# Rotary scores over 128 rows with zeroed key halves, in a one-core hybrid decoder step

## The chip, the cores and the metric

The kernel runs on one core of a Trainium2 chip. The metric is the device time of one execution in microseconds (us). The engines are TensorE (PE; its weight loads are shown as PEld), VectorE (DVE), ScalarE (ACT), GpSimd (POOL) and SyncE (SP), which issues most DMAs.

## The reference, cut to what matters

The program is one step of a two-layer decoder trunk for 512 prompt tokens and 8 samples of 8 new tokens each. The first layer is a convolution mixer with an MLP. The second is multi-head latent attention with 8 heads; its scores are a part over channels plus a rotary part over 64 channels, and all heads share one rotary key.

```python
def latent_scores(q_lat, q_rope, c, kr):
    s = jnp.einsum('bqhc,bkc->bhqk', q_lat, c, preferred_element_type=jnp.float32)
    s = s + jnp.einsum('bqhr,bkr->bhqk', q_rope, kr, preferred_element_type=jnp.float32)
    return s * SM_SCALE
```

For the prompt the scores are causal over 512 keys, in four blocks of 128 queries. For a sample they run over 2048 cached keys and its own 8 new keys. Softmax, values, the output projection, an MLP and a gate follow. All data are float32.

## The kernel before, in words

Each engine runs one program written out by hand; semaphores tie them together.

The rotary queries lie in `QR`: 128 rows by 4 pairs of heads, the even head of a pair in rows 0 to 63 and the odd one in rows 64 to 127. The rotary key lies in `KR` twice, in both halves of the rows, 512 columns for the prompt and 64 for the samples. DVE turns `KR` first (`rotate`, semaphore `rope_step` at 4 when done), and each pair of `QR` later. PE also transposes `KR` and the latent to write them out (`turn_kv`, semaphore `kv_turned`, five blocks).

The prompt's attention goes head by head. A head has four blocks (0 to 3) with 128, 256, 384 and 512 keys. `head_scores` makes a block by two products into one bank: L2895 over the 128 channels, and L2896 over the 64 rows of the head's half of `QR` and `KR`. Each is issued by the compiler as two matmuls of float32. Then DVE masks (L2206), finds the maximum (L2209) and scales it (L2211); ACT takes the exponential with its sum (L1275, and a read of the accumulator); DVE inverts the sum (L2217) and normalises (L2220); PE turns the block (`head_turn`, L2905); ACT copies the turned block (L1286); when a head's four blocks are turned, PE multiplies by the values (`head_out`, L2915) and ACT and DVE split the output in two (L1294, L2225). PE's order for head `hd` is: block 0; turn of block 3 of the head before; block 1; output of the head before; keys of the next head (`head_keys`, L2410 to L2412); turn 0; block 2; a transpose of weights (`head_uk`, L2872); turn 1; for odd heads half of the next pair's values (`pair_values`); block 3; the samples' latent queries (`head_latent`, L2881); for odd heads the other half of the values; turn 2. DVE's order is: top 0, copies of the values (L2186), top 1, norm 0, norm 1, top 2, a copy (L2194), norm 2, the split of the output of the head before (L2225), top 3, a copy (L2198), norm 3, where top is mask, maximum and scale. The first block waits for the last rotations.

POOL makes the low parts of the weights (`lo_next`, L1415 and L1417) in the order of their use. Ahead of the attention it copies the samples' new latent (L1635) and then splits eight parts of the query weights, eight parts of `kvh` (keys and values, two parts to a pair of heads) and four parts of the output weights.

The samples' attention loops over 8 sequences. Per sequence DVE gathers the new keys `NK`, `NKR` and the queries `QS`, `QSR` (`gather`). `QSR` has two planes of 128 rows: plane 0 holds the rotary queries in rows 0 to 63, plane 1 in rows 64 to 127, the other rows are zero (L2366). `new_keys` scores the new keys: four products L3000 over 128 rows and one, L3001, over 64 rows, each two matmuls, then transposes (L3003). Page by page PE transposes keys (L2970), scores (L3012) and multiplies by values (L3046).

Of the kernel before, what the change touches and what calls it, by code (L numbers as in the profile page):

```python
# [33 lines left out]
P = 128  # L34
D = 1024
KT = D // P
TP, TS = 512, 64
T = TP + TS
H = T // 2
NS, TQ = 8, 8  # L40
# [19 lines left out]
NH, DN, DR, DV = 8, 128, 64, 128  # L60
# [29 lines left out]
RAW0, DENSE0, UNIT0, UNITS = {}, {}, {}, {}  # L90
# [35 lines left out]
PART0, PART_AT = [], []  # L126
# [135 lines left out]
def decoder_step(nc, io):  # L262
    with ExitStack() as ctx:
# [3 lines left out]
        def sem(name):  # L267
            return ctx.enter_context(nc.semaphore(name))
# [21 lines left out]
        S = sb("S", [P, 8064])  # L290
# [14 lines left out]

        QR = S[:, 0:2304].rearrange("p (j t) -> p j t", j=4)
        KR = S[:, 2304:2880]
        QLAT = S[:, 2880:4928].rearrange("p (c q) -> p c q", c=4)
        CS = S[:, 4928:5184].rearrange("p (c t) -> p c t", c=4)
        QRS = S[:, 5184:5696]  # L310
# [20 lines left out]
        hi_done, lo_done, pe_read_raw = sem("hi_done"), sem("lo_done"), sem("pe_read_raw")  # L331
# [68 lines left out]
        rope_in, rot_done, rope_step = sem("rope_in"), sem("rot_done"), sem("rope_step")  # L400
        kv_turned, kv_staged, kv_out, cs_done = sem("kv_turned"), sem("kv_staged"), sem("kv_out"), sem("cs_done")
# [7 lines left out]
        def up_n(h, m):  # L409
# [12 lines left out]
        OUTS = 5  # L422
        MERGES = 5

        kvt_done, kvt_used = sem("kvt_done"), sem("kvt_used")
        v_mm, v_used, uk_mm, uk_used, ql_mm, ql_used = (sem("v_mm"), sem("v_used"), sem("uk_mm"), sem("uk_used"),
                                                        sem("ql_mm"), sem("ql_used"))
        s_mm, s_masked, s_max, s_exp, s_rec, p_ready = (sem("s_mm"), sem("s_masked"), sem("s_max"), sem("s_exp"),
# [2 lines left out]
        table_in, page_mm, key_a, key_v, score_mm, new_in = (  # L431
            sem("table_in"), sem("page_mm"), sem("key_a"), sem("key_v"), sem("score_mm"), sem("new_in"))
# [6 lines left out]
        dve_step, dup_set, seen, qsr_zero = sem("dve_step"), sem("dup_set"), sem("seen"), sem("qsr_zero")  # L439
# [192 lines left out]

        STAGES, GATHER = ("sq", "acc"), ("R2", "root")
        scratch = flat["acc"]
        NK, NKR = scratch[:, 0:32].rearrange("p (c t) -> p c t", c=4), scratch[0:DR, 32:40]
        SN, PN = scratch[0:64, 64:72], scratch[0:64, 72:80]

        TOP, ALPHA, PSUMS = (scratch[:, 80 + 8 * k:88 + 8 * k] for k in range(3))
# [10 lines left out]
        def col(t, j):  # L649
            return t[:, j:j + 1]  # L650
# [756 lines left out]
        def _(pool):  # L1407
# [17 lines left out]
            def lo_next(n=1):  # L1425

                for w in range(part[0], min(part[0] + n, len(PART_AT))):
                    lo_part(w)
                part[0] += n
# [203 lines left out]
            lo_next(2)  # L1633
            pool.wait_ge(ck_val, 8)
            nc.gpsimd.tensor_copy(CS[:, :, :], CK[:, :, TP:T]).then_inc(cs_done, 1)  # L1635
            lo_next(8)
            lo_next(8)
            lo_next(4)
            after_mixer("y1")
            mlp(1)  # L1640

# [2 lines left out]
        def _(dve):  # L1644
# [622 lines left out]
            def gather(i):  # L2267

                dve.wait_ge(new_nat, i + 1)
                nc.vector.tensor_copy(NK, CS[:, :, bass.ds(TQ * i, TQ)]).then_inc(new_in, 1)  # L2270
                nc.vector.tensor_copy(NKR, KR[0:DR, bass.ds(TP + TQ * i, TQ)]).then_inc(new_in, 1)
                nc.vector.tensor_copy(QS, QLAT[:, :, bass.ds(64 * i, 64)]).then_inc(new_in, 1)
                for r in range(2):
                    rows = slice(DR * r, DR * r + DR)
                    nc.vector.tensor_copy(QSR[rows, r, :], QRS[rows, bass.ds(64 * i, 64)]).then_inc(new_in, 1)
# [88 lines left out]
                    new_top(i + 1)  # L2364

            nc.vector.memset(QSR, 0.0).then_inc(qsr_zero, 1)  # L2366
            nc.vector.memset(col(TOP, 4), NEG).then_inc(qsr_zero, 1)
            nc.vector.memset(col(PSUMS, 4), 0.0).then_inc(qsr_zero, 1)
            for r in range(2):
                nc.vector.tensor_copy(SWAP[:, 64 * r:64 * r + 64], ident[:, 64 - 64 * r:128 - 64 * r]).then_inc(fixed, 1)  # L2370
            nc.vector.tensor_tensor(TWICE, ident[:, 0:64], ident[:, 64:128], ALU.add).then_inc(fixed, 1)
            dve.wait_ge(qsr_zero, 3)
            dve.wait_ge(fixed, 3)
            gather(0)
            for c in KEY_V:
# [30 lines left out]
        def _(pe):  # L2406
# [478 lines left out]
            def head_scores(hd, qb):  # L2885
                n, w = 4 * hd + qb, (qb + 1) * P
                if qb == 0:
                    pe.wait_ge(kvt_used, hd + 1)
                    pe.wait_ge(rope_step, 4 * (hd // 2) + 8)
                if n >= 2:  # L2890
                    pe.wait_ge(s_exp, n - 1)
                r0 = DR * (hd % 2)
                q = slice(qb * P, (qb + 1) * P)
                dst = bank[4 + n % 2][:, 0:w]
                nc.tensor.matmul(dst, Y[:, hd, q], kT[:, 0:w], start=True, stop=False)  # L2895
                nc.tensor.matmul(dst, QR[r0:r0 + DR, hd // 2, q], KR[r0:r0 + DR, 0:w], start=False, stop=True)\  # L2896
                    .then_inc(s_mm, 1)

            def head_turn(hd, qb):
# [94 lines left out]
            def new_keys(i):  # L2994

                pe.wait_ge(new_in, 5 + 5 * i)
                pe.wait_ge(key_a, 6 + 12 * i)
                dst = bank[3][0:64, 256:264]
                for c in range(4):
                    nc.tensor.matmul(dst, QS[:, c, :], NK[:, c, :], start=c == 0, stop=False)  # L3000
                nc.tensor.matmul(dst, QSR[0:DR, 0, :], NKR, start=False, stop=True).then_inc(new_mm, 1)  # L3001
                for c in range(4):
                    ins = nc.tensor.transpose(bank[4][0:TQ, c * P:(c + 1) * P], NK[:, c, :], ident[:, :])  # L3003
                ins.then_inc(new_nat, 1)
# [181 lines left out]
```

## Time and profile before

| | |
|---|---|
| median of 3 runs | 1830.64 us (1829.95 to 1830.91) |
| span of the profiled execution | 1823.9 us |
| median less span, what lies around it | 6.7 us |
| PE busy | 1744.9 us, 96% |
| DVE, ACT, POOL busy | 912.8, 739.3, 964.8 us |
| mean granted clock of PE | 0.989 |

The runs are timed as a whole; the profile is one execution, told from its first to its last instruction. Matmuls on PE overlap, so what one of them costs is the distance from its start to the start of the next, and not its duration. "L2896" is line 2896 of the kernel. A duration in the timeline is that of a group of like instructions.

### The profile page before, as it was taken

The numbers are of one execution on the slowest core, as the hardware profiler recorded it, in microseconds if no ns is written. First come the engines' busy times: TensorE is split into PE (matmuls) and PEld (weight loads), VectorE is DVE, ScalarE is ACT, GpSimd is POOL, SyncE is SP. The second block draws the span as 40 slices with busy tenths as digits, with TensorE's granted clock in tenths as the row PEclk, the third lists the DMA queues.
The fourth block names the chain that finished last, engine by engine and source line by source line (L and its number), as shares of the span: only waits on it lengthen the run. The fifth ranks groups of instructions, "written<-read, shape, count | busy, mean of one in ns | idle before, by whom it ended". The sixth has DMA issues, their size and how long they took to land.

```text
span 1823.9 us, 33581 instructions
## 1 busy us (share of the span) xinstructions
PE 1744.9 (96%) x12402; PEld 1576.2 (86%) x12402; DVE 912.8 (50%) x2227; ACT 739.3 (41%) x1463; POOL 964.8 (53%) x792
## 2 busy tenths in 40 slices
PE   7998899999999999899999899999989999999998
PEld 6997799998899999899766566666989999999988
DVE  5897799944313646672444444444262222222283
ACT  5565444454444444542233333333343222222342
POOL 4994799977799984753210000002655445555652
PEclk9998999999999999999999999999999999999999
DMA  7321354444355540333002155556412222222201
GB/s 205 106 86 56 125 177 162 163 152 139 116 162 163 167 154 15 119 70 121 4 0 79 47 163 155 156 155 200 146 55 85 69 92 92 91 70 69 93 24 53
DMA packets 183947, 198.58 MB, mean 109 GB/s; under 512 B 33065, under 2 KB 138115, under 8 KB 183826
## 3 DMA queue, kind: packets, MB, share of 16 engines
q1 hardware_dynamic: 179726, 194.28, 34.2%
q10 hardware_dynamic: 4100, 2.68, 0.5%
q8 instruction: 76, 1.25, 0.3%
q14 instruction: 45, 0.37, 0.1%
HBM read 192.14 MB, written 4.79 MB: 108 GB/s over the span
## 4 chain that ended last, share of the span: by engine, by line
PE 75%; POOL 11%; DVE 9%; issue 2%; ACT 2%; DMA 0%; SPq 0%; POOLq 0%; ACTq 0%; DVEq 0%
PE bank L2410 19%; PE bank L2411 19%; PE bank L2412 19%; PE bank L3012 4%; POOL WL L1417 4%; PE bank L2970 3%; PE bank L3046 3%; POOL WL L1415 2%; POOL acc L1442 1%; PE bank L2915 1%; POOL R L1481 1%; POOL root L1481 1%; DVE bank L1689 1%; DVE AL L1661 1%; PE bank L2896 1%
## 5 line engine op out<-in xcount | busy, mean ns | idle before, releaser
L1417 POOL TENSOR_TENSOR WL<-RAW,WH 128x1024 fp32r<-128x1024 f32 (+3 forms) x279 | 574.2, 2065 | 258.9 <-ACT WH L732 257.3
L2410 PE MATMUL bank<-AH,WH 128*128 128x288 f32 x2080 | 626.3, 301 | 30.6 <-DVE AL L1661 14.0
L2411 PE MATMUL bank<-AL,WH 128*128 128x288 f32 x2080 | 617.0, 297 | 0.0
L2412 PE MATMUL bank<-AH,WL 128*128 128x288 f32 x2080 | 616.7, 296 | 0.0
L2410 PEld LDWEIGHTS bank<-AH,WH 128*128 128x128 f32 x2080 | 394.7, 190 | 42.2 <-DVE AL L1661 16.7
L732 ACT ACTIVATE WH<-RAW 128x1024 fp32r<-128x1024 f32 (+1 forms) x281 | 292.0, 1045 | 265.0 <-PE bank L2412 264.6
L2411 PEld LDWEIGHTS bank<-AL,WH 128*128 128x128 f32 x2080 | 394.8, 190 | 0.7
L2412 PEld LDWEIGHTS bank<-AH,WL 128*128 128x128 f32 x2080 | 394.5, 190 | 0.0
L2410 PE MATMUL bank<-BH,WH 128*128 128x288 f32 (+1 forms) x1120 | 336.9, 301 | 13.8 <-DVE S L1710 4.1
L1415 POOL TENSOR_TENSOR WL<-RAW,WH 128x256 fp32r<-128x256 f32 (+2 forms) x135 | 119.2, 904 | 419.2 <-ACT WH L732 419.2
L2412 PE MATMUL bank<-BH,WL 128*128 128x288 f32 (+1 forms) x1120 | 333.5, 298 | 0.0
L2411 PE MATMUL bank<-BL,WH 128*128 128x288 f32 (+1 forms) x1120 | 333.5, 298 | 0.0
L2410 PEld LDWEIGHTS bank<-BH,WH 128*128 128x128 f32 x1120 | 210.5, 188 | 19.4 <-issue 15.5
L2412 PEld LDWEIGHTS bank<-BH,WL 128*128 128x128 f32 x1120 | 210.6, 188 | 1.4
L2411 PEld LDWEIGHTS bank<-BL,WH 128*128 128x128 f32 x1120 | 210.7, 188 | 1.3
L1786 DVE SCALAR_TENSOR_TENSOR bank<-S,taps,bank 128x224 f32<-128x224 f32 x464 | 135.6, 375 | 0.0
L1987 DVE TENSOR_TENSOR prod<-R,bank 128x288 f32<-128x288 f32 x64 | 29.0, 454 | 176.3 <-ACT R L1082 100.5
L1996 DVE TENSOR_TENSOR Y<-Y,bank 128x288 f32<-128x288 f32 x112 | 50.7, 453 | 110.9 <-PE bank L2412 110.8
L1442 POOL TENSOR_TENSOR acc<-acc,sq 128x288 f32<-128x288 f32 x97 | 78.4, 814 | 31.6 <-ACT sq L750 26.9
L1590 POOL TENSOR_TENSOR BL<-prod,BH 128x288 fp32r<-128x288 f32 x64 | 51.4, 809 | 67.1 <-ACT BH L1086 67.1
L3012 PE MATMUL bank<-Y,prod 128*64 128x256 f32 x640 | 76.1, 384 | 0.4 <-ACT Y L1322 0.4
L1874 DVE TENSOR_TENSOR Y<-Y,bank 128x288 f32<-128x288 f32 x112 | 50.2, 452 | 49.0 <-PE bank L2412 49.0
(294 smaller groups left out, 2130.7 us busy)
## 6 DMA issues: line engine op xcount, KB each, us to landing
RAW<-in_w_up SPq DMA_DIRECT2D x48, 1024.0 KB, 5.4
RAW<-in_w_down SPq DMA_DIRECT2D x48, 1024.0 KB, 5.1
RAW<-in_cache_kv_latent SPq DMA_DIRECT2D x128, 256.0 KB, 2.8
RAW<-in_conv_pw SPq DMA_DIRECT2D x16, 512.0 KB, 7.3
RAW<-in_conv_pw SPq DMA_DIRECT2D x8, 1024.0 KB, 5.1
RAW<-in_ple_gate SPq DMA_DIRECT2D x8, 1024.0 KB, 5.1
RAW<-in_cache_k_rope SPq DMA_DIRECT2D x128, 32.0 KB, 2.8
RAW<-in_w_o SPq DMA_DIRECT2D x4, 1024.0 KB, 6.1
```

What stands on the lines that cost most here:

```text
L732: nc.scalar.activation(split_part(WH, d, q), raw_part(d, q), ACT.Copy).then_inc(hi_done, 1)
L1415: nc.gpsimd.tensor_tensor(dst[:, 0:a], src[:, 0:a], hi[:, 0:a], ALU.subtract)
L1417: nc.gpsimd.tensor_tensor(dst, src, hi, ALU.subtract).then_inc(lo_done, 1)
L1442: nc.gpsimd.tensor_tensor(dst, dst, src, ALU.add).then_inc(acc_done, 1)
L1590: nc.gpsimd.tensor_tensor(half(BL, m, h), prod[:, n % 2, :], half(BH, m, h).bitcast(F32), ALU.subtract).then_inc(u_lo, 1)
L1786: nc.vector.scalar_tensor_tensor(out=run if c < CW - 1 else out, in0=src, scalar=w, in1=run, op0=ALU.mult, op1=ALU.add).then_inc(conv_late, 1)
L2410: nc.tensor.matmul(out, wh, xh, start=first, stop=False)
L2411: nc.tensor.matmul(out, wh, xl, start=False, stop=False)
L2412: return nc.tensor.matmul(out, wl, xh, start=False, stop=last)
L2970: ins = nc.tensor.transpose(bank[4 + c][:, q * P:(q + 1) * P], src[:, q * CL + c * P:q * CL + (c + 1) * P], ident[:, :])
L3012: ins = nc.tensor.matmul(bank[2][64 * g:64 * g + 64, 0:256], q, k, start=c == 0, stop=c == 4)
L3046: ins = nc.tensor.matmul(dst[g], SPT[:, k, 64 * g:64 * g + 64], src[:, b * CL:(b + 1) * CL], start=k == 0 and (j > 0 or g == 1), stop=k == 1)
```

## The change: what it does

The rotary products run over all 128 rows. `QR[:, pair, q]`, with both heads of a pair, is multiplied by a key whose half for the other head is zero. `KRZ` holds two such keys: for odd heads `KR` itself with rows 0 to 63 of its 512 prompt columns overwritten by zeros; for even heads a new area (later that of `QRS`) with the key copied to rows 0 to 63 and zeros below. POOL makes them: a memset after its copy of the samples' latent, and, after the splits of the query weights and of the first pair of heads, a copy and a second memset, which waits until `KR` has been transposed for output. A new semaphore `key_halves` counts them, and PE waits for the third ahead of the first block's rotary product. For the samples, `NKR` has 128 rows, of which DVE sets the lower 64 to zero once, and L3001 uses plane 0 of `QSR` whole.

```diff
+        KRZ = [S[:, 5184:5696], S[:, 2304:2816]]
...
-        NK, NKR = scratch[:, 0:32].rearrange("p (c t) -> p c t", c=4), scratch[0:DR, 32:40]
+        NK, NKR = scratch[:, 0:32].rearrange("p (c t) -> p c t", c=4), scratch[:, 32:40]
...
             nc.gpsimd.tensor_copy(CS[:, :, :], CK[:, :, TP:T]).then_inc(cs_done, 1)
-            lo_next(8)
-            lo_next(8)
-            lo_next(4)
+            pool.wait_ge(cs_done, 1)
+            nc.gpsimd.memset(KRZ[0][DR:P], 0.0).then_inc(key_halves, 1)
+            pool.wait_ge(key_halves, 1)
+            rest = part[0] + 20
+            lo_next(PART0[DENSE0["kvh"]] + 2 - part[0])
+            pool.wait_ge(lo_done, part[0])
+            pool.wait_ge(rope_step, 4)
+            nc.gpsimd.tensor_copy(KRZ[0][0:DR], KR[0:DR, 0:TP]).then_inc(key_halves, 1)
+            pool.wait_ge(kv_turned, 5)
+            pool.wait_ge(key_halves, 2)
+            nc.gpsimd.memset(KRZ[1][0:DR], 0.0).then_inc(key_halves, 1)
+            pool.wait_ge(key_halves, 3)
+            lo_next(rest - part[0])
...
-                nc.vector.tensor_copy(NKR, KR[0:DR, bass.ds(TP + TQ * i, TQ)]).then_inc(new_in, 1)
+                nc.vector.tensor_copy(NKR[0:DR], KR[0:DR, bass.ds(TP + TQ * i, TQ)]).then_inc(new_in, 1)
...
             nc.vector.memset(QSR, 0.0).then_inc(qsr_zero, 1)
+            nc.vector.memset(NKR[DR:P], 0.0).then_inc(qsr_zero, 1)
...
-                r0 = DR * (hd % 2)
+                if n == 0:
+                    pe.wait_ge(key_halves, 3)
...
-                nc.tensor.matmul(dst, QR[r0:r0 + DR, hd // 2, q], KR[r0:r0 + DR, 0:w], start=False, stop=True)\
+                nc.tensor.matmul(dst, QR[:, hd // 2, q], KRZ[hd % 2][:, 0:w], start=False, stop=True)\
                     .then_inc(s_mm, 1)
...
-                nc.tensor.matmul(dst, QSR[0:DR, 0, :], NKR, start=False, stop=True).then_inc(new_mm, 1)
+                nc.tensor.matmul(dst, QSR[:, 0, :], NKR, start=False, stop=True).then_inc(new_mm, 1)
```

## Rows read from the trace of the kernel before

**Rows 1.** The page's chain that ended last, shares of the span by engine.
```profile
PE 75%; POOL 11%; DVE 9%; issue 2%; ACT 2%; DMA 0%; SPq 0%; POOLq 0%; ACTq 0%; DVEq 0%
```

**Rows 2.** Windows: us, busy (instructions) of PE, PEld, DVE, ACT, POOL, PE's clock, DMA.
```profile
887.00:1026.00 139.00, 129.58 (x644) 87.63 (x643) 68.97 (x212) 43.60 (x114) 9.40 (x4) 0.98 0.12 35
...
1056.00:1263.00 207.00, 207.00 (x1509) 125.95 (x1507) 97.15 (x265) 75.19 (x219) 0.39 (x1) 1.00 0.53 156
```

**Rows 3.** PE's waits, 887 to 1026 us: total, times, longest.
```profile
PE bank L2905 <- DVE scaled L2220: 5.7, 5, 1.5
PE bank L2905 <- DVE prod L2220: 2.5, 2, 2.2
```

**Rows 4.** Timelines of PE and PEld, 899 to 909 us, small windows: start, us, instruction.
```profile
899.56 0.59 PE L2895 MATMUL bank<-sq,Y 128*128 128x512 f32 x1
899.99 0.59 PE L2895 MATMUL bank<-sq,Y 128*128 128x512 f32 x1
900.51 0.69 PE L2896 MATMUL bank<-S 64*128 64x512 f32 x1
900.51 0.29 PEld L2896 LDWEIGHTS bank<-S 64*128 64x128 f32 x2 [0.76 <-issue]
901.56 1.10 PE L2881 MATMUL bank<-Y,acc 128*128 128x64 f32 x8
...
906.17 2.42 PE L2915 MATMUL bank<-S,root 128*128 128x512 f32 x8
908.35 0.48 PE L2410 MATMUL bank<-BH,WH 128*128 128x512 f32 x1
```

**Rows 5.** Timeline of head 2's blocks 2 and 3, 932 to 938 us.
```profile
932.15 0.30 DVE L2206 TENSOR_TENSOR bank<-bank,R 128x128 f32<-128x128 f32 x1 [1.49 <-PE bank L2896]
...
934.51 0.68 DVE L2225 TENSOR_TENSOR AL<-bank,AH 128x512 fp32r<-128x512 f32 x1
...
935.11 0.29 DVE L2206 TENSOR_TENSOR bank<-bank,R 128x128 f32<-128x128 f32 x1
...
937.35 0.52 DVE L2220 TENSOR_SCALAR scaled<-scaled,tiny 128x512 f32<-128x512 f32 x1
...
937.92 0.66 PE L2905 MATMUL bank<-ident,scaled 128*128 128x128 f32 x4 [1.08 <-DVE scaled L2220]
```

**Rows 6.** Timeline, head 4's first exponential and head 3's output.
```profile
924.34 0.37 ACT L1275 ACTIVATE prod<-bank,tiny 128x128 f32<-128x128 f32 x1 [1.00 <-DVE tiny L2211]
...
925.34 2.42 PE L2915 MATMUL bank<-S,root 128*128 128x512 f32 x8 [0.16 <-ACT S L1286]
```

**Rows 7.** Timeline of DVE, the last rotation ahead of head 0.
```profile
893.53 0.76 DVE L2160 TENSOR_TENSOR S<-S,prod 128x576 f32<-128x576 f32 x1
```

**Rows 8.** Timeline of PE, the new keys of one sequence.
```profile
1147.37 0.63 PE L3000 MATMUL bank<-acc,prod 128*64 128x8 f32 x8
1147.93 0.28 PE L3001 MATMUL bank<-acc,prod 64*64 64x8 f32 x2
1148.14 0.60 PE L3003 MATMUL bank<-ident,acc 128*8 128x128 f32 x4
```

**Rows 9.** Timeline of POOL ahead of the attention.
```profile
815.47 0.39 POOL L1635 COPY S<-S 128x256 f32<-128x256 f32 x1
...
871.65 9.57 POOL L1417 TENSOR_TENSOR WL<-RAW,WH 128x1024 fp32r<-128x1024 f32 x4 [11.76 <-ACT WH L732]
```

**Rows 10.** Timeline of PE, the first sequence's new keys.
```profile
1029.57 0.60 PE L3000 MATMUL bank<-acc,prod 128*64 128x8 f32 x8 [0.56 <-ACT Y L1322]
```

**Rows 11.** Windows (columns as in Rows 2) and timeline of PE, head 7's output.
```profile
1020.80:1027.60 6.80, 6.11 (x17) 4.07 (x16) 0.59 (x1) 1.56 (x3) 0.00 (x0) 0.50 0.16 50
...
1021.71 4.63 PE L2915 MATMUL bank<-S,root 128*128 128x512 f32 x8 [0.69 <-ACT S L1286]
...
1026.14 0.42 PE L2970 MATMUL bank<-ident,RAW 128*128 128x128 f32 x1
```

More of the change, by code:

```diff
@@ L423, in decoder_step @@
         MERGES = 5
-        kvt_done, kvt_used = sem("kvt_done"), sem("kvt_used")
+        kvt_done, kvt_used, key_halves = sem("kvt_done"), sem("kvt_used"), sem("key_halves")
         v_mm, v_used, uk_mm, uk_used, ql_mm, ql_used = (sem("v_mm"), sem("v_used"), sem("uk_mm"), sem("uk_used"),
@@ L2371, in _ @@
             nc.vector.tensor_tensor(TWICE, ident[:, 0:64], ident[:, 64:128], ALU.add).then_inc(fixed, 1)
-            dve.wait_ge(qsr_zero, 3)
+            dve.wait_ge(qsr_zero, 4)
             dve.wait_ge(fixed, 3)
```

## Prediction

> **What bounds the kernel now.** I read the page's chain first: TensorE (PE) holds 75% of it [rows 1], in a span of 1823.9 us. Then the windows of the two stages that the change touches. In the prompt's attention (887 to 1026 us) PE is busy 129.6 of 139 us, VectorE (DVE) 69.0 and ScalarE (ACT) 43.6; in the body of the samples' attention (1056 to 1263) PE is busy 207.0 of 207 us [rows 2]. So the second stage is PE's alone: each us less of PE work there is a us of the end. In the first the longest waits of PE are for the normalised scores (L2220), 5.7 and 2.5 us [rows 3]: PE and the softmax chain take turns, and a saving counts only where it is PE's turn. What follows after 1263 us starts from PE's last output of this stage and moves with it.
>
> **What the score matmul costs.** One block of scores is two full-height matmuls (L2895, 128 rows) and two of 64 rows (L2896). At 512 columns the starts tell the cost [rows 4]: the second L2895 starts 0.43 us after the first (899.56, 899.99), the first L2896 0.52 after that (900.51), and the next work, L2881 at 128 rows again, 1.05 after the first L2896 (901.56), where twice 0.43 is 0.86. Columns and type are the same; so leaving a height costs 0.09, and the matmuls at the other height with the way back another 0.19. That all four end in one sum in one bank isn't the reason: eight L2915 (512, 384, 256 and 128 columns, each twice, 2560 in all) into one bank take 2.18 us (906.17 to 908.35), 0.43 per 512 columns. The first matmul after the way back may be slow like the first at 64 rows: nothing, or half of the 0.19. So a block pays 0.28 to 0.38 us; I take the middle, **0.33**. I split the 0.19 evenly, one half for the first matmul at 64 rows and one for the way back; then **0.19** (0.09 + 0.10) of the 0.33 lies ahead of the end of the block's last matmul, and 0.14 behind it. The zeroed rows cost no columns. 32 blocks make 10.6 us of PE time.
>
> A rule speaks against it. The weight load of L2896 starts with its matmul at 900.51, after 0.76 us without any load [rows 4]: the loads of both L2895 were over at 899.75, before the first of these matmuls had made way for the second. Full-height loads are hidden here, and the 64-row one is late. The Trainium skill (TensorE: Matmul & The Clock Gate, section "The mechanism") says that a weight load overlaps a running matmul only if its row group differs; by that the second load of each pair would have stood bare. The trace disagrees, with those 0.76 us.
>
> **Where the saving reaches the end.** PE's order (blocks 0 to 3 of a head, turns, keys, outputs) fixes it.
> - Even heads 2, 4 and 6. Behind block 2 everything is DVE's: its mask at 932.15, normalising, the split of an output (L2225, 934.51), and block 3's mask at 935.11 with no idle time ahead of it, so DVE hadn't waited for block 3; normalising block 3 ends at 937.87, and PE's turn starts at 937.92 after an idle 1.08 us [rows 5]. The output after that waits for ACT's copy of this turn, which stands behind DVE as well. So 0.19 of block 2 is gained; its other 0.14, block 3, and blocks 0 and 1 of the next head (0.33 each) turn into idle time. Three times 0.19 = 0.57.
> - Odd heads 1, 3 and 5, with half a value product on either side of block 3: no idle until the output. Blocks 2 and 3 count whole, 0.66. Then the output at 925.34 waits for ACT (0.16 idle), whose copy of the turned scores is queued behind the exponential of the next head's block 0, at 924.34 [rows 6]; that block gives 0.19, and block 1's 0.33 is lost in the wait. Three times 0.85 = 2.55.
> - Head 0: DVE still rotates queries until 894.29 [rows 7], so blocks 0 and 1 give nothing; block 2 whole and block 3's 0.19 make 0.52. Head 7 has no value product behind it; I take the same 0.33 and 0.19, 0.52.
>
> Sum for the prompt: 0.57 + 2.55 + 1.04 = **4.2 us** of 10.6.
>
> **Samples.** Per sequence eight L3000 take 0.56 us (1147.37 to 1147.93), the two L3001 0.21, to L3003 at 1148.14 [rows 8]. Eight at 0.06 are 0.48, so 0.08 of the 0.56 is the change of height ahead of L3001. At 128 rows the two take 0.12, and one change stays (L3003 has yet another shape): 0.48 + 0.12 + 0.08 = 0.68 for 0.77, 0.09 less, eight times **0.7 us**, all PE's. Bounds: 0.07 apiece, for which 0.56 leaves no change at all, 0.07 less each or 0.6 us; 0.05 apiece, 0.11 less or 0.9.
>
> **What is added.** POOL: a memset of 64x512, a copy and a memset of the same size. The nearest row: a copy of 128x256 in 0.39 us [rows 9]; twice the length, 0.78, so I take 0.8 each, bounds 0.4 and 1.0. The first memset lies far ahead of the four weight splits from 871.65 on, before which POOL waits 11.76 us for ACT [rows 9]; it is swallowed there. The other two stand after the first two of the four, at 876.4; the two splits behind them end at 882.8 instead of 881.2. They serve heads 2 and 3, whose first keys run at 908.35 [rows 4], so nobody waits. PE's new wait is met at 878.0; the stage's first block cannot be masked before 894.29 [rows 7], 16 us of cover; if that were gone, each us would be paid whole. The waits ahead of the copy (rotated keys, the fifth turned block) hang on PE's work in the query products, which head 0 needs as well; were they late, POOL's two splits would be late next, and head 2's keys after them, at 908.35. DVE: one memset of 64x8 ahead of the first gather; the mask of 128x128 takes 0.30 [rows 5], so 0 to 0.3. PE waits 0.56 us for ACT there, not for DVE [rows 10]; cost 0, or the 0.3 without that cover. PE's new wait itself is one semaphore. No DMA is added or moved past a queue; SP's loads of the cache wait for the last split of this stage, not for these.
>
> **Forecast.** 4.2 + 0.7 = 4.9 us. Between the profile's span, 1823.9, and the runs' median, 1830.64, lie 6.7 us that I take as unchanged: a span of 1819.0, and 1830.64 - 4.9 = **1825.7 us**. Its own range is 1823.6 (0.38 a block, 4.8, with 0.7, and a fourth of the lost 6.4) to 1826.9 (0.28 a block, 3.6, with 0.6, and 0.1 more wait in five heads).
>
> **Rivals.**
> - *The clock falls once or twice.* PE idles more in the even heads: the 1.08 us ahead of the turn become about 1.9 (0.14 + 0.33 + 0.33 more). At the end of this stage, after a wait of 1.5 us [rows 3], the granted clock is 0.50 (1.2 GHz) from 1020.8 to 1027.6, and the output's eight matmuls take 4.43 us (1021.71 to 1026.14) [rows 11] instead of 2.18 [rows 4]: 2.25 us a fall. For it: the wait grows past that one. Against: the stage's mean of 0.98 [rows 2] is what 5.2 of its 139 us at 0.50 make, so the clock fell nowhere else in it, not even behind the wait of 2.2 us [rows 3]. The Trainium skill (the same page, section "HAM oscillation") says that waits between bursts of matmuls bring the clock down; the trace agrees at 1020.8, and not behind the 1.08 us of head 2. One fall: 1827.9; two: 1830.2. Chance 0.25.
> - *Slower: the clock falls in all four even heads.* Place: the output behind the idle turn of heads 0, 2, 4 and 6. Price 4 x 2.25 = 9.0, less 4.9: 1834.7. It decides from the third fall on (6.8 against 4.9). Against it: none of the four waits did it before, and in head 0 block 3 counts, so that the wait there grows by less. Chance 0.05.
> - *More comes through.* If DVE's chain follows PE more closely than I read, up to 10.6 + 0.7 could: 1819.3; half way from the forecast, 1822.5. Against: the mask at 935.11 stands behind L2225, not behind PE. Chance 0.10.
> - *Nothing.* The longer steps come from something other than the height (the tile that L2896 reads, say) and stay: 1830.6. Against: L2915 reads that tile too, without them. Chance 0.05.
> - *Bare loads.* A load is 0.15 us (two L2896 in 0.29, [rows 4]). If the 64 new full-height ones stood bare, 9.6 of 10.6 us of PE time would be taken back, and with the same share reaching the end 4.2 become 0.4: 1829.5. Chance 0.03.
>
> **Chances and range.** Forecast 0.52, falls 0.25, slower 0.05, more 0.10, nothing 0.05, bare loads 0.03. What can be told from no change is 0.2%, 3.7 us. Faster by that: the forecast, the case of more, and of the falls those where the sum is larger (0.08): 0.70. Within: the other falls (0.17), nothing and bare loads: 0.25. Slower 0.05. The range goes from 1823.0, a little short of half the case of more, to 1828.6, one fall with the low sum (3.6 + 0.6 - 2.25 gained); left out are part of both and the cases beyond.
>
> **What would show it.** L2896 with 128 rows, its second start 0.43 after the first, L2881 right behind; idle time ahead of the even heads' turn up by 0.8; PE's waits in the stage up by about the 6.4 lost; L3001 at 0.06; key_halves never the end of a wait. I am wrong if the steps of 0.52 stay at 128 rows, if the clock shows 0.50 between 905 and 1015 us, or if PE waits at the first block.

## The result, and the profile after

The changed kernel takes 1822.28 us (median of 20 runs, 1820.35 to 1829.62), the kernel before 1829.29 (20 runs, 1823.34 to 1836.55): a ratio of 0.9962 (95% interval 0.9952 to 0.9973), or 7.0 us less (4.9 to 8.8). The profiled execution spans 1820.2 us, for 1823.9 before: only 3.7 us less. The two differences aren't the same thing, and most of this study is about the 3.3 us between them.

First the work that was changed. In the windows (us, then busy time and instructions of PE, PEld, DVE, ACT, POOL, PE's clock, DMA) PE is busy for 4.5 us less in the prompt's stage and sits idle 13.9 us for 9.4 [rows 2]; in the samples' stage it is full until the stage ends, now at 1261.9 us and so inside the window.

```profile
887.00:1026.00 139.00, 125.11 (x672) 94.20 (x670) 71.24 (x225) 45.59 (x118) 9.41 (x4) 0.98 0.12 35
1056.00:1263.00 207.00, 206.31 (x1501) 125.13 (x1499) 97.37 (x265) 76.19 (x222) 3.21 (x3) 1.00 0.54 159
```

The timeline of PE around head 0's block 3 (start, duration of the group, instruction) answers to [rows 4]:

```profile
900.43 1.02 PE L2908 MATMUL bank<-sq,Y 128*128 128x512 f32 x2
901.29 1.02 PE L2909 MATMUL bank<-S 128*128 128x512 f32 x2
902.15 0.55 PE L2893 MATMUL bank<-Y,acc 128*128 128x64 f32 x4
```

Each pair now takes 0.86 us to the start of the next work, twice 0.43, where the rotary pair took 1.05 and its first matmul came 0.09 late. The load of the second pair lies under the matmuls of the first, as the timeline of PEld shows:

```profile
900.86 0.19 PEld L2909 LDWEIGHTS bank<-S 128*128 128x128 f32 x1 [0.24 <-issue]
```

A sequence's new keys [rows 8] now go in one step of 0.49 us for the eight products, 0.19 for the two, 0.68 in all for 0.77:

```profile
1114.01 0.63 PE L3013 MATMUL bank<-acc,prod 128*64 128x8 f32 x8
1114.50 0.26 PE L3014 MATMUL bank<-acc,prod 128*64 128x8 f32 x2
```

Next, where the end gets it. I took the distances between the first matmuls of the outputs (L2915 before, L2928 after), the first blocks and the new keys of the sequences, in both timelines. The starts of three outputs after, whose fellows before began at 906.17, 925.34 [rows 4, 6] and 939.62, are:

```profile
906.85 2.42 PE L2928 MATMUL bank<-S,root 128*128 128x512 f32 x8 [0.17 <-ACT S L1287]
...
925.09 1.12 PE L2928 MATMUL bank<-S,root 128*128 128x512 f32 x2 [0.17 <-ACT S L1287]
...
939.17 0.70 PE L2928 MATMUL bank<-S,root 128*128 128x512 f32 x1 [0.18 <-ACT S L1287]
```

| distance, us | before | after | difference | forecast |
|---|---|---|---|---|
| start of the span to the first block | 891.73 | 892.96 | +1.23 | 0 |
| first block to output 0 | 14.44 | 13.89 | -0.55 | -0.52 |
| outputs 0 to 1, 2 to 3, 4 to 5 (odd heads) | 19.17, 19.17, 19.18 | 18.24, 18.23, 18.24 | -0.93, -0.94, -0.94 | -0.85 each |
| outputs 1 to 2, 3 to 4, 5 to 6 (even heads) | 14.28, 14.40, 14.26 | 14.08, 14.22, 14.05 | -0.20, -0.18, -0.21 | -0.19 each |
| output 6 to 7 | 15.08 | 14.81 | -0.27 | -0.52 |
| output 7 to the first new keys, and that sequence | 35.37 | 35.28 | -0.09 | -0.09 |
| six more sequences | 30.10 | 30.01 | -0.09 each | -0.09 |

Below the first row they come, with 0.05 behind the last sequence, to -4.9 us, the forecast's sum, in nearly its shares; two of these, head 7's and that of the first new keys, lie where the granted clock is at 0.50 in both profiles, and the third group below tells them without that. The first row takes 1.2 back: 3.7, which is what the spans show.

That first row is a wait that the forecast had covered. PE's waits from 880 to 1026 us (total, times, longest; the first two answer to [rows 3]) hold a new one, for a rotated query; before, its like took 0.4 us:

```profile
PE bank L2918 <- DVE scaled L2231: 7.8, 5, 1.8
PE bank L2918 <- DVE prod L2231: 3.2, 2, 2.2
PE bank L2928 <- ACT S L1287: 1.9, 8, 0.7
PE bank L2818 <- DVE S L2171: 1.7, 1, 1.7
```

DVE is late there since one product, whose two sources lie in SBUF, takes 2.87 us. Four rows of its timeline: the first products of that rotation, the slow one, the sum behind it, and the same product in the next rotation:

```profile
879.47 0.82 DVE L2167 TENSOR_TENSOR prod<-bank,S 128x512 f32<-128x512 f32 x2 [1.46 <-PE bank L2819]
880.21 2.87 DVE L2169 TENSOR_TENSOR S<-S 128x576 f32<-128x576 f32 x1
883.11 0.76 DVE L2171 TENSOR_TENSOR S<-S,prod 128x576 f32<-128x576 f32 x1
...
886.06 0.75 DVE L2169 TENSOR_TENSOR S<-S 128x576 f32<-128x576 f32 x1
```

The kernel before had a slow one too, 1.54 us:

```profile
879.57 0.82 DVE L2156 TENSOR_TENSOR prod<-bank,S 128x512 f32<-128x512 f32 x2 [1.46 <-PE bank L2807]
880.30 1.54 DVE L2158 TENSOR_TENSOR S<-S 128x576 f32<-128x576 f32 x1
```

From the first product of this rotation to the first block it takes 13.49 us after and 12.16 before: 1.33 us of delay. POOL's timeline after, which answers to [rows 9], has the copy and the memset in between, and the splits behind them:

```profile
871.55 4.80 POOL L1418 TENSOR_TENSOR WL<-RAW,WH 128x1024 fp32r<-128x1024 f32 x2 [11.76 <-ACT WH L733]
876.42 0.60 POOL L1644 COPY S<-S 64x512 f32<-64x512 f32 x1
877.14 0.52 POOL L1647 MEMSET S<- 64x512 f32 x1
877.74 4.72 POOL L1418 TENSOR_TENSOR WL<-RAW,WH 128x1024 fp32r<-128x1024 f32 x2
```

POOL's splits end at 882.46 us, before at 881.22 [rows 9]. DVE's product ends at 883.08 and 881.84: in both 0.62 us after POOL, and where POOL does nothing it takes 0.75 in all. So it ends only when POOL is done. The product ahead of it, of a bank and SBUF, runs under the same splits and takes 0.82 us for two, as in the other rotations. The Trainium skill (SBUF — State Buffer, section "Who interferes with whom") says that a DVE instruction with two SBUF inputs contends with a GpSimd instruction that reads SBUF, for a port pair that is an exclusive lock. The trace agrees, with these 0.62 us.

So the working theory: the switch of height (64 rows among products of 128) is worth 4.9 us, POOL's later splits take back 1.2, and the rest of the 7.0 isn't the change's own work but the granted clock in executions other than the two profiled ones. The rivals: that the rest is a gain which these two profiles happen not to show; that the delay comes from PE's wait for `key_halves`; and that the sum is right by accident, with other shares in odd and even heads.

### The profile page after: what moved, and what is told of

It is laid out like the page before. It is cut to its first block and busy times, and to the rows that moved or that the text cites. A ratio compares the mean times of both kernels' runs of the same rounds, so it can differ in the third digit from the quotient of the medians.

```text
span 1820.2 us, 33590 instructions
## 1 busy us (share of the span) xinstructions
PE 1735.6 (95%) x12402; PEld 1578.6 (87%) x12402; DVE 914.2 (50%) x2228; ACT 739.2 (41%) x1463; POOL 966.6 (53%) x795
## 5 line engine op out<-in xcount | busy, mean ns | idle before, releaser
L2422 PE MATMUL bank<-AH,WH 128*128 128x288 f32 x2080 | 626.3, 301 | 30.6 <-DVE AL L1672 13.9
```

Of the source, the lines that this page charges most:

```text
L2422: nc.tensor.matmul(out, wh, xh, start=first, stop=False)
```

## The experiments

Kernels of one group ran on one chip and share the runs of the kernel before; the second and third group had the same chip. A stretch with a granted clock of 0.50 is called a fall.

### First group (kernel before: 1828.35 us, 1823.64 to 1833.37, 31 runs)

**The kernel before once more.** No edit.

> The kernel before, unchanged, to get the granted clock of each of its executions. Its 20 runs spread from 1823.3 to 1836.6 us, those of the changed kernel from 1820.4 to 1823.8 with one at 1829.6, and the changed kernel's runs at mean clock 0.990 take 1820.4, at 0.988 1822.4, at 0.986 1829.6. Theory (the spread is the clock, falling behind waits of the attention in some executions and not in others): times and mean clocks of this kernel go together, 1823 to 1826 us at 0.989 to 0.990 and 1830 and more at 0.986 or below; its median is 5 to 8 us above the changed kernel's because it falls more often, while at equal clock the two differ by the 3.7 us of the two profiles. Rival (the spread has another source, such as transfers): the clock of slow and quick executions is the same to 0.001, and at equal clock the two kernels differ by 7 us.

Measured: 1830.38 us (1824.42 to 1832.73, 12 runs), ratio 1.0008 (0.9991 to 1.0024). In every run the time is the span plus 1.8 us, so not 6.7 but 1.8 lie around it. What differs is the mean granted clock. Of the 31 runs beside it the 14 with a mean of 0.989 or 0.990 took 1823.6 to 1826.1 us, the 17 with 0.984 to 0.988 took 1828.2 to 1833.4. With a span of 1823.9 the execution profiled at first was one of the quicker ones. This kernel's own profile (span 1828.3) shows where the clock goes, in the windows (columns as above):

```profile
905.00:939.00 34.00, 32.20 (x165) 22.27 (x165) 17.01 (x56) 12.21 (x31) 4.70 (x2) 1.00 0.00 0
939.10:945.90 6.80, 6.80 (x14) 3.70 (x15) 0.47 (x3) 0.95 (x3) 0.00 (x0) 0.50 0.01 2
945.90:1015.00 69.10, 64.80 (x331) 44.68 (x329) 33.50 (x106) 22.97 (x59) 4.71 (x2) 1.00 0.18 52
```

and on PE's timeline, behind head 2's turn:

```profile
938.97 1.02 PE L2905 MATMUL bank<-ident,scaled 128*128 128x128 f32 x4 [1.08 <-DVE scaled L2220]
939.78 1.06 PE L2895 MATMUL bank<-sq,Y 128*128 128x256 f32 x2
940.77 1.22 PE L2896 MATMUL bank<-S 64*128 64x256 f32 x2
```

It is the 1.08 us of [rows 5], to the hundredth. There the clock stayed; here it is at 0.50 (1.2 GHz) for 6.8 us, and the distances from output 1 to 2 and 2 to 3 are 15.52 and 21.16 us for 14.28 and 19.17, 3.2 us more. Another fall that the first profile doesn't have, from 768.4 to 771.8 us, lies ahead of the attention, and the first block starts 1.06 us later (892.79). Together that is 4.3 of the 4.4 us by which this span is the longer one. So the same code after the same wait loses the clock in one execution and not in another.

At equal clock the kernels differ by less than expected where they are quick and by more where they are not: at 0.990 by 3.3 us (the five runs here at 1823.64 to 1823.99, six of the changed kernel's seven at 1820.35 to 1820.67), at 0.988 by nearly 6 (1828.17 and 1828.35 here, 1821.54 to 1823.55 for the changed kernel). So the mean clock goes with the time within a kernel, but doesn't turn one kernel's time into the other's.

**The copy and the memset ahead of all four splits.** The same work as in the changed kernel, except that both stand before the first pair's splits, while POOL would wait for ACT.

```diff
-            lo_next(PART0[DENSE0["kvh"]] + 2 - part[0])
+            lo_next(PART0[DENSE0["kvh"]] - part[0])
```

> The changed kernel with POOL's copy and second memset put ahead of the first of the four splits for keys and values, where POOL waits 11.8 us for ACT, instead of between the second and the third; the splits then end when they did before. Theory (the second rotation's product L2169 was held for 2.87 us, 1.54 before, because it can't run to its end while POOL still splits, which it did until 882.46 instead of 881.22): that product takes 1.5 us again, PE's wait ahead of the second rotation falls from 1.74 to 0.4, the first block starts at 891.7, and the kernel gains 1.2 us on the changed one, a span of 1818.9 at the same clock, or some 0.9939 to 0.995 of the kernel before. Rival (the product was long for another reason, such as the new semaphore or the place of the key): still 2.9 us and no gain.

Measured: 1820.83 us (1819.53 to 1821.79, 8 runs), ratio 0.9961 (0.9947 to 0.9976). POOL's four splits stand together again and end at 880.68; DVE's product is back at the 1.54 us of the kernel before, and PE's wait at 0.4; from the rotation's first product to the first block it takes 12.16 us again.

```profile
871.18 9.50 POOL L1418 TENSOR_TENSOR WL<-RAW,WH 128x1024 fp32r<-128x1024 f32 x4 [3.32 <-ACT WH L733]
```

and of DVE's timeline:

```profile
879.77 1.54 DVE L2169 TENSOR_TENSOR S<-S 128x576 f32<-128x576 f32 x1
```

Once more the product ends 0.63 us behind POOL (881.31 and 880.68). PE's wait for `key_halves` is still in the program and ends none of PE's idle time. So the delay is the splits', not the semaphore's.

**POOL's part alone.** The zeroed keys are made as in the changed kernel, but PE multiplies 64 rows in prompt and samples.

```diff
-                nc.tensor.matmul(dst, QR[:, hd // 2, q], KRZ[hd % 2][:, 0:w], start=False, stop=True)\
+                nc.tensor.matmul(dst, QR[r0:r0 + DR, hd // 2, q], KRZ[hd % 2][r0:r0 + DR, 0:w], start=False, stop=True)\
...
-                nc.tensor.matmul(dst, QSR[:, 0, :], NKR, start=False, stop=True).then_inc(new_mm, 1)
+                nc.tensor.matmul(dst, QSR[0:DR, 0, :], NKR[0:DR], start=False, stop=True).then_inc(new_mm, 1)
```

> The changed kernel's work of POOL and DVE and PE's new wait, but PE multiplies 64 rows as before, for the prompt (with the key from its new place) and for the samples. Theory: the steps of 0.52 at 512 columns are back, the sum of outputs is as before, and the delay ahead of the first block stays: first block at 892.9 to 893.0, the kernel 1.2 us slower than the kernel before at the same clock, ratio about 1.0007, with the same spread of its executions as the kernel before. Rival (the gain lies in the data's place or in the order of POOL's work and not in the height of the matmul): 3 us or more faster than before.

Measured: 1832.79 us (1831.51 to 1834.38, 12 runs), ratio 1.0024 (1.0012 to 1.0037), all at mean clocks of 0.985 to 0.987. The distances are those of the kernel before (14.43, 19.18, 14.27), and the held product, with 13.49 us from the rotation's first product to the first block, is that of the changed one:

```profile
880.89 2.88 DVE L2169 TENSOR_TENSOR S<-S 128x576 f32<-128x576 f32 x1
```

So the delay comes with POOL's part, and the gain with the height. The 4.4 us that it is slower are more than the 1.2 expected: the profile has falls in three places of the attention (973.7 to 980.5, 1018.1 to 1024.9, 1028.3 to 1035.2) and one ahead of it (765.5 to 768.9) that the changed kernel's doesn't have. Nor did the spread come as expected: all twelve runs lie within 2.9 us at a low clock, none among the quick ones. Why the clock falls in every run here stays open.

**The samples' part alone.** The kernel before with `NKR` of 128 rows.

```diff
-                nc.tensor.matmul(dst, QSR[0:DR, 0, :], NKR, start=False, stop=True).then_inc(new_mm, 1)
+                nc.tensor.matmul(dst, QSR[:, 0, :], NKR, start=False, stop=True).then_inc(new_mm, 1)
```

> The change for the samples alone; the prompt's scores as before. Theory: the round of a sequence falls from 30.10 to 30.01 us, 0.7 us in all, a span of about 1823.1 at the clock of the profile before, ratio 0.9996; the outputs of the prompt stay 19.17 and 14.28 us apart, and the spread of executions is that of the kernel before, 10 us and more. Rival (the samples' part has a share in the narrower spread): a spread of less than 5 us, and 3 us or more gained in the median.

Measured: 1830.14 us (1822.93 to 1833.55, 12 runs), ratio 1.0003 (0.9988 to 1.0018): by time alone nothing can be told. By the trace the sequences take 30.01 us for 30.10, with the prompt's distances unchanged (19.18, 14.29). From the first new keys to the end that is 0.5 us (793.8 for 794.3), of the 0.7 expected, under a spread of 10.

### Second group (kernel before: 1829.3 us, 1825.05 to 1833.67, 12 runs)

**The kernel before with unread products in PE's waits.** Products that nothing reads stand ahead of the turn of block 3 in heads 0, 2, 4 and 6 and around head 7's turns and output. All else is the kernel before, 64 rows included.

```diff
+            def fill(b, *widths):
+                for w in widths:
+                    nc.tensor.matmul(bank[b][:, 0:w], ident[:, :], QR[:, 0, 0:w], start=True, stop=True)
...
+                if qb == 3 and hd == NH - 1:
+                    pe.wait_ge(v_used, 2 * NH)
+                    fill(1, 512, 256)
+                elif qb == 3 and hd % 2 == 0:
+                    fill(0, *((384,) if hd else (384,)))
+                elif qb == 0 and hd == NH - 1:
+                    fill(0, 512, 256)
...
+                if hd == NH - 1:
+                    fill(1, 256)
```

> The kernel before with products that nobody reads put into PE's waits of the prompt's attention: one of 384 columns ahead of the turn of block 3 in heads 0, 2, 4, 6 (waits of 0.8 to 1.2 us), 768 columns ahead of head 7's turns 0 and 3 (waits of 2.2 and 1.5 us) and 256 ahead of its output (0.7 us). No score is made quicker. Theory (the 5 to 7 us by which the median of the kernel before lies above its quickest runs are falls of the clock behind these waits): the clock stays up through the attention, mean 0.991, the executions lie within 3 us, and the median is 1820 to 1823 us, 6 us or more below the kernel before, though every step of 0.52 us is still there. Rival (the spread isn't the clock's, or the waits do not cause it): median and spread as before, 1828 to 1830 and 10 us, or slower by what the filling delays.

Measured: 1823.68 us (1822.77 to 1824.37, 5 runs), ratio 0.9964 (0.9951 to 0.9978), mean clocks 0.991 and 0.992. The granted clock doesn't fall between 825 and 1821 us, and the window reads

```profile
887.00:1026.00 139.00, 135.90 (x678) 90.89 (x677) 69.77 (x217) 44.91 (x117) 9.42 (x4) 1.00 0.12 35
```

The distances of the mid heads are unchanged (19.15, 14.31). PE does more work than before and the kernel is 5.6 us faster, and its runs lie within 1.6 us for 8.6. The median is a little above the 1820 to 1823 expected, and the rival, no effect, is out. So what the falls cost the median of the kernel before is some 5 to 6 us, as much as the whole change brings on this chip.

**The changed kernel once more.** No edit.

> The changed kernel again, beside the versions of it. Theory: mean clocks 0.988 to 0.990, 1820.4 to 1823.8 us; falls in the middle heads last 3.4 us here, where they lasted 6.8 us and more in the kernels with 64-row products. Rival (the narrower spread was chance): a spread of 8 us or more and a median above 1825.

Measured: 1823.66 us (1819.83 to 1824.59, 5 runs), ratio 0.9965 (0.9951 to 0.9978). Its profile, span 1818.0, has a single fall in this stage, at 1015.2 to 1022.1, on head 7's output, so it says nothing on how long falls in the middle heads last; two of the five runs are slower than expected.

**The later two splits behind all rotations.** The early copy and memset as above, and the second pair of splits waits until the last query is rotated (`rope_step` at 20).

```diff
+            lo_next(2)
+            pool.wait_ge(rope_step, 20)
             lo_next(rest - part[0])
```

> The changed kernel with POOL's copy and second memset ahead of the splits for keys and values, as in the version with the early copy, and the third and fourth split put behind the last rotation of the queries (about 893 us) instead of under the first. They then end near 899, and head 2's keys need them at about 907. Theory (a rotation's product on DVE can't end while POOL splits): the product L2169 at 879 takes 0.75 us like its three fellows and not 1.54, and the first block starts 0.4 to 0.8 us earlier than with the early copy: PE's wait of 0.4 ahead of the second rotation goes, and what is left is hidden. Rival (the 1.54 us come from elsewhere): no change against the version with the early copy.

Measured: 1824.11 us (1822.84 to 1826.54, 8 runs), ratio 0.9970 (0.9958 to 0.9983). The kernel with the copy early had 0.9961 on its own chip, within the noise of this, where a gain was expected. All rotations take 0.75 us now, and from the first product of the second rotation to the first block it takes 11.48 us for 12.16, as expected; but the splits hold another DVE instruction from SBUF to SBUF, head 0's normalising, which takes 0.29 us elsewhere. Its row and POOL's:

```profile
895.36 2.38 DVE L2233 TENSOR_SCALAR prod<-prod,tiny 128x128 f32<-128x128 f32 x1
```

```profile
892.98 4.68 POOL L1418 TENSOR_TENSOR WL<-RAW,WH 128x1024 fp32r<-128x1024 f32 x2 [17.19 <-DVE S L2173]
```

The first block to output 0 takes 15.98 us for 13.89. The 0.7 us gained ahead of the first block are lost behind it three times over; an expectation that looked at the rotations alone was wrong.

**The same with unread products.** The edit above with the products of the filled kernel before, 512 and 256 columns wide ahead of the even heads' turn.

> The version with the late splits, and products that nobody reads in PE's waits: 768 columns ahead of the turn of block 3 in heads 2, 4, 6 and 512 in head 0, 768 ahead of head 7's turns 0 and 3, 256 ahead of its output. Theory (falls of the clock are what is left between the executions, and the one behind head 7 costs 2 to 3 us in nearly all): no 0.50 between 890 and 1030 us, mean clock 0.991, spread within 2 us, median 1815 to 1817. Rival (the filling only delays the turns): equal to the late splits or slower by some tenths per head.

Measured: 1820.40 us (1819.96 to 1822.80, 5 runs), ratio 0.9951 (0.9938 to 0.9965). The median is 3.4 us above the 1817 that was to be its upper bound. One fall is left in the attention, at 898.8 to 902.2 behind the held normalising (first block to output 0: 17.66 us), and none later.

### Third group (kernel before: 1829.7 us, 1825.71 to 1832.88, 11 runs)

**128 rows in odd heads alone, and in even heads alone.** Both have the copy and the memset early; the second has `hd % 2 == 0`.

```diff
+                rows = slice(0, P) if hd % 2 else slice(DR * (hd % 2), DR * (hd % 2) + DR)
...
-                nc.tensor.matmul(dst, QR[:, hd // 2, q], KRZ[hd % 2][:, 0:w], start=False, stop=True)\
+                nc.tensor.matmul(dst, QR[rows, hd // 2, q], KRZ[hd % 2][rows, 0:w], start=False, stop=True)\
```

> The version with the early copy, with 128-row rotary products in heads 1, 3, 5 and 7 only; the even heads multiply 64 rows. Read are the distances between the outputs of the heads in the profile, which were 14.44 us from the first block to output 0, then 19.17 and 14.28 in turn, and 15.08 to output 7, and with the change 13.89, 18.24, 14.08 and 14.80. Theory (blocks 2 and 3 of odd heads count whole, their blocks 0 and 1 are lost in waits): 14.44 to output 0, 18.5 (0.66 off) where an odd head's blocks lie, 14.28 unchanged elsewhere, 14.8 to output 7. Rival (every block of a head counts alike, a quarter of a head's part each): about 0.55 off both kinds of distance.

> The version with the early copy, with 128-row rotary products in heads 0, 2, 4 and 6 only. Theory (of an even head's blocks, block 2 gives 0.19 and block 0, through the exponential ahead of the copy, another 0.19; the rest is lost in DVE's chain): 13.9 us to output 0, 18.95 to 19.0 for the distances of odd heads (0.19 off), 14.08 for those of even heads (0.19 off), 15.08 to output 7. Rival (every block counts alike): 0.55 off both. Together with the odd heads' version the savings should add up to those of the whole change.

Measured, one run each: 1826.43 and 1835.78 us. Their distances where the clock is whole:

| distance, us | before | odd alone | even alone | both |
|---|---|---|---|---|
| first block to output 0 | 14.44 | 14.42 | 13.89 | 13.89 |
| output 0 to 1 | 19.17 | 18.45 | 18.98 | 18.24 |
| output 1 to 2 | 14.28 | | 14.10 | 14.08 |
| output 5 to 6 | 14.26 | 14.24 | | 14.05 |

Of the 0.93 us of an odd head's distance 0.72 come from the odd heads' blocks and 0.19 from the even heads'; of the 0.20 of an even head's 0.18 come from the even heads' blocks and 0.02 from the odd ones'. An empty cell is a distance that contains a fall. So the split by heads is as forecast, and not a sum that fits by accident; which of a head's four blocks gives it is argued from PE's order and not shown. The times are the clock's: with odd heads alone it falls in four places of this stage for 3.4 us, with even heads alone in two of 3.4, and then for the longest stretch in any of these profiles:

```profile
1007.80:1038.50 30.70, 27.45 (x74) 16.84 (x73) 8.70 (x25) 6.15 (x16) 0.00 (x0) 0.50 0.14 39
```

**The early copy with unread products.**

> The version with the early copy, with products that nobody reads in PE's waits (768 columns ahead of the turn of block 3 in heads 2, 4, 6, 512 in head 0, 768 ahead of head 7's turns 0 and 3, 256 ahead of its output). Theory: no fall of the clock between 890 and 1030 us, the 2.2 us between output 7 and the samples that the fall cost come back (7.64 to 5.4 us, as in the other filled kernels), spread within 2 us, median 1817 to 1819, mean clock 0.991. Rival (falls elsewhere in the program take its place): 1820 and above.

Measured: 1819.76 us (1818.28 to 1820.92, 6 runs), ratio 0.9946 (0.9934 to 0.9959). The clock doesn't fall from 827 to 1817 us, the distances stay at 18.25 and 14.09, and from output 7 to the first new keys it takes 5.43 us for 7.64. The median is 0.8 us above the 1817 to 1819 expected; falls ahead of the attention are left (one at 769.4, which some of the other profiles don't have).

Beside the filled kernel before (its filling is narrower in the even heads) this shows the change without a fall in the attention: from the first block to the end 924.7 us for 929.6, **4.9** less. Up to output 7 it is 4.5, with 0.54 in head 7 (outputs 6 to 7 in 14.50 us for 15.04). Behind output 7 it is 0.4 only, since the first new keys now wait longer for DVE, which has one more memset ahead of them; the kernel before and then this one:

```profile
1027.35 0.60 PE L3013 MATMUL bank<-acc,prod 128*64 128x8 f32 x8 [0.56 <-DVE prod L2275]
```

```profile
1024.68 0.63 PE L3026 MATMUL bank<-acc,prod 128*64 128x8 f32 x8 [0.72 <-DVE prod L2286]
```

**Each split of the second pair between two rotations.** The same, with POOL's two splits after `rope_step` 8 and 12, so that each runs while DVE waits for PE or reads a bank.

```diff
+            lo_next(2)
+            pool.wait_ge(rope_step, 8)
+            lo_next()
+            pool.wait_ge(rope_step, 12)
             lo_next(rest - part[0])
```

> The same with the third and fourth split for keys and values each put behind a rotation (when rotation 1 and rotation 2 are through), so that POOL splits while DVE waits for PE or works on banks, and neither a rotation's product nor head 0's normalising falls under a split. Theory (what DVE does from SBUF to SBUF isn't finished while POOL splits; what reads a bank is): the product L2171 takes 0.75 us in all four rotations and L2233 0.29 in head 0; the first block starts near 890.4 and output 0 comes 13.9 us later; 0.6 to 0.8 us quicker than the version with the early copy and the filling at equal clock. Rival (each split holds up one operation wherever it is put): one long L2171 or L2233 of 1.5 us or more, and no gain.

Measured: **1817.92 us** (1815.65 to 1818.61, 6 runs), ratio 0.9935 (0.9922 to 0.9948), 1.8 us below the one before on the same chip, though the two intervals overlap. It beats both kernels. The 0.7 us expected are in the trace: 11.47 us from the rotation's first product to the first block (which starts at 892.01, not near 890.4) for 12.17, and 924.7 from there to the end in both. The rest of the 1.8 isn't the splits'. They fit between DVE's products, and no rotation is held:

```profile
882.90 2.38 POOL L1418 TENSOR_TENSOR WL<-RAW,WH 128x1024 fp32r<-128x1024 f32 x1 [5.44 <-DVE S L2175]
886.77 2.37 POOL L1418 TENSOR_TENSOR WL<-RAW,WH 128x1024 fp32r<-128x1024 f32 x1 [1.49 <-DVE S L2175]
```

```profile
881.28 0.75 DVE L2173 TENSOR_TENSOR S<-S 128x576 f32<-128x576 f32 x1
...
885.13 0.77 DVE L2173 TENSOR_TENSOR S<-S 128x576 f32<-128x576 f32 x1
```

## Why the prediction was wrong

The time, 1822.28 us, lies 0.7 below the range and 3.4 below the forecast. The sum of the change's own work was right, in part by luck; the base to which it was applied, and one wait, were not.

**The base.** The step that failed is this: "Between the profile's span, 1823.9, and the runs' median, 1830.64, lie 6.7 us that I take as unchanged". What lies around a span is 1.8 us in every run. The other 4.9 us were time inside other executions, in which the clock fell more often than in the profiled one. That part does change: the median of the changed kernel lies 1.9 us above its runs at a mean clock of 0.990 (six of seven at 1820.35 to 1820.67), that of the kernel before 5.5 above its own (1823.64 to 1823.99, first group). So 3.6 us of the difference lie there, which is about what the medians differ beyond the two profiled spans (7.0 less 3.7, or 3.3). That it was falls is shown by the unread products, which take 5.6 us off the kernel before without any of the change. A further part is chance: the median of three runs, 1830.64, stood 1.35 us above that of twenty. The miss of 3.4 is this 1.35 and those 3.3, less the 1.2 of POOL's splits.

**The falls as a rival.** The prediction priced them at 2.25 us each and put them on the changed kernel alone, as a loss. The mechanism exists, the fall at 939.1 costs 3.2, and the kernel before pays more of them than the changed one. That "the clock fell nowhere else in it" held for one execution; another of the same code has the fall behind the very 1.08 us that the prediction cleared. The Trainium skill (TensorE: Matmul & The Clock Gate, section "HAM oscillation") says that waits between bursts of matmuls bring the clock down. The trace of the kernel before, run again, agrees at 939.1 us; its first profile, with the same wait, doesn't.

Why the changed kernel loses less, with longer waits at these turns (1.51 us at head 2 for 1.08), stays open. In its versions the falls behind the even heads' turns, where they come, last 3.4 us, and in the kernels with 64 rows throughout 6.8 (939.1, 973.7). But with odd heads alone, and so 64 rows in the even ones, they last 3.4 as well, and 128 rows in the even heads alone gave the 30.7 us above, each in one run. What decides whether the clock falls, and for how long, was not found.

**"So nobody waits"**, of the two splits behind POOL's copy and memset. Their end was well placed (882.46 us for 882.8; the copy and the memset take 0.60 and 0.52 for 0.8 each), and the keys they serve were not late. What was missing is who else is held while they run: DVE's rotation product, from 1.54 to 2.87 us, and behind it PE, 1.2 us. With the copy early it is gone, with POOL's part alone it is there, and with the splits between the rotations even the 1.54 becomes 0.75.

**What held.** The price of a block: from the first L2895 to the next work takes 0.29 us less, and that work 0.05 (transposes behind block 2) to 0.10 (L2881 behind block 3), 0.34 to 0.39 for the 0.33 taken, which is near the upper bound. Head by head the shares came as forecast, by the table and by the runs with one kind of head. One slip in the labels: the output and the exponential of [rows 6] are heads 1's and 2's, not 3's and 4's; the pattern repeats, so no number hangs on it. Head 7 gave 0.27 of its 0.52 in a distance that contains a fall in both kernels, and 0.54 without one. The samples gave 0.09 a sequence. The loads are not bare. `key_halves` ends no wait.

**What came out less than said.** The idle time ahead of head 2's turn grew by 0.43 us and not by 0.8, and PE's idle time in the stage by 4.5 and not by 6.4. Some of the lost time stands elsewhere: the even heads' outputs, which waited for nothing, now wait 0.17 or 0.18 us for ACT, five waits of that kind in the stretch from output 0 to 4 for two.

**Two misses in the sum that cancel.** Without falls the prompt gives 4.5 us for the 4.2 and the samples 0.4 for the 0.7. What the samples lack is DVE's memset, which was put at nothing because PE waited for ACT there [rows 10]. In the kernel before that holds where a fall slows PE; in the filled kernels DVE ends that wait, with and without the memset. From its first memset to the gathered queries it takes 1.62 us for 1.38, and the first new keys come 0.16 us later after output 7. The rest lies in the first sequence, 27.64 us for 27.56; POOL's part alone, with the memset and 64 rows, has these 27.64 too.

## What to carry to other kernels

Before a forecast is set against a median, hold the profiled span against the spans of the other runs: a gap that isn't constant is time in which the kernel behaves otherwise, and the change may alter that as well. When work on POOL moves, look at every DVE instruction from SBUF to SBUF that it will then overlap, and not only at who reads POOL's result. And a matmul of another height among full ones costs 0.34 to 0.39 us a visit here at 384 and 512 columns, and 0.09 at 8, so zero rows that cost no columns can be the cheaper operand; but count only the blocks that stand on PE's side of a wait.

## What the runs showed of the hardware

- DVE's rotation product from SBUF to SBUF, started under a run of POOL's splits, ended 0.62 or 0.63 us after the last of them: 1.54, 2.87 and 1.54 us for 0.75. A 128x128 normalising, with one source in SBUF, took 2.38 us for 0.29 and ended 0.08 after them.
- After an identical wait of 1.08 us the granted clock fell to 0.50 in one execution and stayed whole in another. The runs of that kernel, whose clock goes with their time, spread over 10 us in 1830; with its waits in the attention filled, over 1.6.
- Products that nobody reads, put into waits of PE, made the kernel before 5.6 us faster (1829.3 to 1823.68) and its runs closer together.
